# Moving ScalarE's evictions behind the next exponential, with two score pairs in every attention block

## The diff under test

Four things. Scores alternate between the two pairs in every block. Everything else that attention needs goes through bank 7 in every block; between the blocks banks 2, 3 and 7 are still used in turn. ScalarE follows its own list, `scalar_order`, in which an eviction placed inside attention comes after the next exponential. The last two pieces of `mod` move from the stretch between blocks 0 and 1 into the filler of block 1. Also, a group that is half done is completed before an output transpose (`ot`), since both now need bank 7.

```diff
@@ -197,6 +197,8 @@
         kv = nx and gb + 1 != BATCH2
         if nx:
             out += [(("x", gb + 1, kc), 0.6) for kc in range(8)]
+        if gb == 1:
+            out += [(("mod", jj), 3.6) for jj in (10, 11)]
         for tt in range(4):
             if gb > 0:
                 out += [(("wo", gb - 1, tt, h, p), 0.87) for h in range(2) for p in range(2)]
@@ -233,7 +235,7 @@
                     out += [("qkT", gb, tt - 1, 1)]
             out += [("qkT", gb, 3, 1)]
         if gb == 1:
-            out += [("mod", N_EARLY + 4 + i) for i in range(4)]
+            out += [("mod", jj) for jj in (8, 9)]
         out += [("ot", gb - 1, 3)]
         return out
 
@@ -262,6 +264,9 @@
                 if h > 0 and kt == min(2, nkt - 3):
                     out += [("finB", gb, h - 1)]
                 if h > 0 and kt == min(5, nkt - 1):
+                    if work and work[0][0][0] in ("q", "k", "v", "wo") and work[0][0][-1] == 1:
+                        out += [work[0][0]]
+                        spent += work.pop(0)[1]
                     out += [("ot", gb, h - 1)]
         return out + [item for item, _ in work]
 
@@ -285,6 +290,26 @@
         plan += attention(gb)
     plan += [("finA", LAST, 3), ("finB", LAST, 3), ("ot", LAST, 3)]
 
+    def scalar_order():
+
+        out, held, inside = [], [], False
+        for it in plan:
+            if it[0] == "score":
+                inside = True
+            elif it[0] == "value":
+                out += [it] + held
+                held = []
+            elif it[0] == "finA" and it[2] == 3:
+                out += held + [it]
+                held, inside = [], False
+            elif inside:
+                held += [it]
+            else:
+                out += [it]
+        return out
+
+    act_plan = scalar_order()
+
     def order_b(on_tr, on_ffn, on_y, on_ln):
 
         for blk in range(NGB):
@@ -309,11 +334,16 @@
         last_on[bk] = g
 
     turn = 0
-    inside_last = False
+    inside = False
+    pair1_users = {}
     for it in plan:
         kind = it[0]
-        if kind == "score" and it[1] == LAST:
-            inside_last = True
+        if kind == "score" and it[2:] == (0, 0):
+            inside = True
+            pair1_users[it[1]] = [last_on[2], last_on[3]]
+        if kind == "finA" and it[2] == 3:
+            inside = False
+            last_on[2] = last_on[3] = ("exp", it[1], 3, nkt_of(it[1]) - 1)
         if kind in ("x", "sv", "ot", "qkT"):
             gs_ = [it]
         elif kind in ("u", "s", "q", "k", "v") and it[3] == 0:
@@ -325,14 +355,15 @@
         else:
             continue
         for g in gs_:
-            give(g, 7 if inside_last else (2, 3, 7)[turn % 3])
+            give(g, 7 if inside else (2, 3, 7)[turn % 3])
             turn += 1
-    pair1_users = [last_on.get(2), last_on.get(3)]
     for n in range(8):
         give(("wo", LAST, n // 2, n % 2), n % 4)
 
     def free(g):
 
+        if g[0] == "exp":
+            return "Pt", g[1:]
         return {"x": "hT", "u": "uT", "s": "gsv", "q": "ropeq", "k": "ropek", "v": "V", "qkT": "qkTev",
                 "sv": "catsgu", "wo": "ywo", "ot": "catatt", "mod": "modev"}[g[0]], g
 
@@ -346,7 +377,7 @@
     p_order = list(p_no)
 
     def pair_of(gb, kt):
-        return kt % 2 if gb == LAST else 0
+        return kt % 2
 
     def prev_exp(gb, h, kt, back):
 
@@ -482,13 +513,13 @@
             q0 = q0_of(gb, kt)
             pair = pair_of(gb, kt)
             sb0 = 2 * pair
-            if (gb, h, kt) == (LAST, 0, 1):
-
-                for g in pair1_users:
+            if (h, kt) == (0, 1):
+
+                for g in pair1_users[gb]:
                     name, key = free(g)
                     pe.wait_ge(sem(name), at(name, key))
             else:
-                p = prev_exp(gb, h, kt, 2 if gb == LAST and (h, kt) != (0, 0) else 1)
+                p = prev_exp(gb, h, kt, 1 if (h, kt) == (0, 0) else 2)
                 if p is not None:
                     pe.wait_ge(sem("Pt"), at("Pt", p))
             if (h, kt) == (0, 0):
@@ -743,7 +774,7 @@
                 o_out(gb, 3, 1)
                 o_out(gb, 3, 2)
 
-        for it in plan:
+        for it in act_plan:
             kind, args = it[0], it[1:]
             if kind == "x":
                 x(*args)
```

## The computation

```python
h = x * (1.0 + scale1) + shift1
proj = h @ w_in                       # q, k, v, u and s columns, 512 each
attn_out = _diff_attention(proj[..., :o1], proj[..., o1:o2], proj[..., o2:o3], ...)
sgu_out = _spatial_gating(gelu(proj[..., o3:]), ...)
mix = concatenate([attn_out, sgu_out], axis=-1) @ w_o
x = _layernorm(ALPHA * x + gate1 * mix, ln1_g, ln1_b)
h2 = x * (1.0 + scale2) + shift2
x = _layernorm(ALPHA * x + gate2 * swiglu(h2), ln2_g, ln2_b)

# _diff_attention: 4 heads, each with two softmaxes over 64 features
s = einsum('bhcqd,bhckd->bhcqk', qi, k);  s = where(kpos <= qpos, s, min)
p = softmax(s, axis=-1);  a = p[:, :, 0] - lam * p[:, :, 1]
o = einsum('bhqk,bhke->bhqe', a, v);  return rmsnorm(o, subln_g) * (1 - lam_init)
```

## Baseline

| what | before |
|---|---|
| time, median of 3 runs | 2155.25 us (2153.5 to 2156.43) |
| the profiled execution's own time, and its span | 2150.33 us, 2149.3 us |
| TensorE matmul (PE) busy, share of the span | 1798.1 us, 84% |
| VectorE (DVE) busy | 925.3 us, 43% |
| ScalarE (ACT) busy | 654.3 us, 30% |
| exponentials, line 732 | 320, 284.5 us busy |
| score matmuls, line 500, idle ahead of them | 180.5 us, of it 178.6 us for line 732 |
| value matmuls, line 522, busy; idle ahead of them | 196.5 us; 15.9 us |

### One profiled run, no edit

How to read it: one execution, slowest core, us unless ns; L and a number is a source line. 1 busy time by engine, 2 the same in 40 slices (tenths; PEclk the granted TensorE clock), 3 DMA queues, 4 the chain that set the end, 5 groups by cost and what they waited for, 6 DMA issues and landing times.

```text
span 2149.3 us, 28612 instructions; the slowest of 8 cores (2136.7 to 2149.3 us)
## 1 busy us (share of the span) xinstructions
PE 1798.1 (84%) x10464; PEld 891.6 (41%) x10464; DVE 925.3 (43%) x1878; ACT 654.3 (30%) x1029; POOL 221.1 (10%) x208
## 2 busy tenths in 40 slices
PE   0678577777778878777886899999999999999998
PEld 0344334433444343343443344444444444444443
DVE  1235265443254756534455426162524334252625
ACT  0244244444555343444563111111111111111110
POOL 1202111001001111100222201010000000010101
PEclk9999798887799989989998899999999999999999
DMA  9965410100110211110475943020111102020201
GB/s 176 181 111 67 79 51 29 69 30 20 60 40 20 99 46 53 40 50 20 86 102 122 207 83 108 1 97 22 69 49 57 62 28 90 11 108 10 89 1 59
DMA packets 89052, 145.21 MB, mean 68 GB/s; under 512 B 22099, under 2 KB 59219, under 8 KB 88918
## 3 DMA queue, kind: packets, MB, share of 16 engines
q1 hardware_dynamic: 31670, 106.16, 14.2%
q0 software_dynamic: 57248, 37.23, 13.4%
HBM read 147.04 MB, written 33.55 MB: 84 GB/s over the span
## 4 chain that ended last, share of the span: by engine, by line
PE 73%; ACT 8%; DVE 6%; issue 6%; DMA 4%; POOL 2%; another core or an unknown queue 0%; DVEq 0%; ACTq 0%; SPq 0%; POOLq 0%
PE pair L603 14%; PE pair L598 14%; PE bank L615 14%; ACT P L732 6%; PE bank L522 6%; PE pair L425 5%; PE pair L500 4%; PE bank L425 3%; PE pair L468 3%; DMA w_in_sb<-w_in 2%; PE bank L468 2%; DMA kT<-ada_w 2%; PE bank L563 1%; PE pair L397 1%; PE pair L505 1%
## 5 line engine op out<-in xcount | busy, mean ns | idle before, releaser
L732 ACT ACTIVATE P<-pair 128x1024 bf16<-128x1024 f32 (+1 forms) x320 | 284.5, 894 | 180.3 <-PE pair L500 119.9
L598 PE MATMUL pair<-h2T,wg_sb 128*128 128x512 bf16 x1408 | 333.2, 379 | 4.2 <-DVE ytmp L866 4.2
L603 PE MATMUL pair<-h2T,wu_sb 128*128 128x512 bf16 x1408 | 333.8, 380 | 0.0
L1060 DVE TENSOR_TENSOR gT<-pair,sg 128x512 bf16<-128x512 f32 x176 | 121.0, 691 | 440.7 <-PE pair L603 440.7
L615 PE MATMUL bank<-wd_sb,gT 128*128 128x512 bf16 x1408 | 308.6, 379 | 0.0
L789 ACT ACTIVATE sg<-pair 128x512 f32<-128x512 f32 x176 | 105.1, 597 | 558.0 <-PE pair L598 558.0
L500 PE MATMUL pair<-qT,kT 64*128 64x512 bf16 (+3 forms) x640 | 123.7, 378 | 180.5 <-ACT P L732 178.6
L522 PE MATMUL bank<-V,P 128*128 128x129 bf16 x2176 | 196.5, 235 | 15.9 <-ACT P L732 15.1
L598 PEld LDWEIGHTS pair<-h2T,wg_sb 128*128 128x128 bf16 x1408 | 137.7, 98 | 170.7 <-issue 4.9
L603 PEld LDWEIGHTS pair<-h2T,wu_sb 128*128 128x128 bf16 x1408 | 138.2, 98 | 167.2 <-issue 2.1
L615 PEld LDWEIGHTS bank<-wd_sb,gT 128*128 128x128 bf16 x1408 | 137.8, 98 | 159.8
(11 more groups left out here) (156 smaller groups left out, 1797.2 us busy)
## 6 DMA issues: line engine op xcount, KB each, us to landing
xbuf<-x SPq DMA_DIRECT2D x64, 512.0 KB, 5.2
y<-xbuf SPq DMA_DIRECT2D x32, 512.0 KB, 2.6
xt<-y SPq DMA_DIRECT2D x32, 512.0 KB, 4.5
xr<-y SPq DMA_DIRECT2D x32, 512.0 KB, 3.5
y<-xr SPq DMA_DIRECT2D x32, 512.0 KB, 2.6
wg_sb<-w_gate POOLq DMA_DIRECT2D x11, 512.0 KB, 16.8
wu_sb<-w_up POOLq DMA_DIRECT2D x11, 512.0 KB, 20.6
wd_sb<-w_down POOLq DMA_DIRECT2D x11, 512.0 KB, 34.4
```

Source lines behind the costliest of these rows:

```text
L598: mm = pe.matmul(banks[bg][:, :], wg[f // 2][:, kc, (f % 2) * 128:(f % 2 + 1) * 128], h2T[:, kc, :], start=(kc == 0), stop=(kc == 7))
L603: mm = pe.matmul(banks[bu][:, :], wu[f // 2][:, kc, (f % 2) * 128:(f % 2 + 1) * 128], h2T[:, kc, :], start=(kc == 0), stop=(kc == 7))
L732: a = act.activation(out=Pt[n % 3][:, :, q0:512], in_=pairs[pair_of(gb, kt)][:, :, q0:512], func=AF.Exp, scale=0.125)
L1060: i = v.tensor_tensor(out=gT[:, f, :], in0=banks[2 * (f % 2) + 1][:, :], in1=sg[f % 2][:], op=ALU.mult)
```

## On the chip

The edit cost 5.0% of the run time.

The changed kernel takes 2263.55 us (median of 4 runs, 2261.55 to 2268.08) against 2155.84 us (4 runs, 2153.5 to 2159.37) for the kernel before on the same chips: a ratio of 1.0501, 95% interval 1.0479 to 1.0524. It is 108 us, or 5%, slower. All eight cores are alike (spans 2246.5 to 2260.5 us). In many executions on these chips some cores, mostly one whole die, fell to a lower granted clock and took longer: such runs are left out of all times and ratios, and a trace is read, where nothing else is said, on a core that was not affected.

What follows compares the result with a forecast made beforehand. The prediction took scores waiting for exponentials in attention (178.6 us) as the bound. Gains of 125 and 10 us less 60 us for the shared bank gave 75 us, hence 2080 us, 3.5% less, range 2045 to 2125 us.

Steps and rivals of the forecast that it cites:

- What bounds the kernel before: In attention, TensorE loses most to scores waiting for the exponential before, often behind filler evictions; 178.6 us.
- At most steps: In attention, the wait ending last at most steps is a score's for the exponential before; 135 of 320 steps cited.
- The change removes both causes: Attention, mainly blocks 0 to 6: scores wait two exponentials back, exponentials run during values and filler; some 125 us removed.
- the pace of the last block: Block 7, already with two pairs, shows the pace to expect: 31 exponentials in 50 us against 36 in 100 us.
- 10 us from the moved mod pieces: Of the 16.3 us wait for the ada_w piece, about 10 us come back, since attention now runs meanwhile.
- two groups in five at a net 0.55 us, about 60 us: Attention's about 280 filler groups share one bank; two in five wait for an eviction, costing about 60 us.
- The 1.5 us that the prediction took as the full price: Average wait for an eviction where filler groups follow directly in one bank, taken from block 7; up to 1.7 us.
- The deduction to 0.55 us: Each wait for the shared filler bank was lowered to net 0.55 us by setting freed exponential time against it.
- The rival that took the full 1.5 us for two groups in five: Filler queues on the one bank behind VectorE's long operations: 170 us outweighs 135 us, about 2190 us; slower given 0.10.
- That blocks 0, 1, 4 and 5, with 16 or 32 exponential steps each for the filler of a whole block, gain least and pay most: In these blocks, with much filler per step, the exponentials' gain is least and the shared bank's cost greatest; no size given.
- the way to end slower: Filler groups queue on the one bank behind VectorE's long operations in attention; 170 us, about 2190 us; slower given 0.10.

## Afterwards

### Why the prediction was wrong

The prediction gave 2080 us with 0.86 for faster; the kernel takes 2263.55 us, 5.0% longer than before, and outside its range of 2045 to 2125 us.

**The main cause.** All of attention's filler goes through one PSUM bank, and TensorE waits after two groups in three until the bank has been read. With a second filler bank and everything else as changed, the kernel took 2054.2 us, 209 us less. With the single bank put alone into the kernel before, it took 2403.3 us, 247 us more. And with ScalarE's new order, the time was 1974 us with three filler banks and one score pair, and 2268.6 us with one of each, 295 us more (the last two `mod` pieces moved with it). The Trainium skill (Perfetto Trace Analysis, Matmuls) says that independent matmul groups should rotate through different banks, so that the reading of one overlaps the matmuls of the next; the runs agree, at a price here of 247 and 295 us.

**What bounds the kernel before: right.** The prediction said that scores waiting for exponentials (178.6 us) are what TensorE loses in attention, and that filler evictions ahead of the exponential are part of it. Moving the evictions alone, on the kernel before, gave 182 us, with that wait down to 46.6 us. "At most steps" was too much: the wait stood at 135 of 320.

**"The change removes both causes", the single score pair and the order, some 125 us: right for the order, the size too small, and the pair hardly a cause.** The waits of scores and values for exponentials fell from 193.7 to 22.8 us, by 171 us. But the new order does nearly all of it. With one pair put back the changed kernel took 2268.6 us, the same within the interval. In the old order, with one filler bank, the second pair was worth more, 38 us together with the moved mod pieces (2403.3 to 2365.7 us). The prediction took the pace of the last block, 31 exponentials in 50 us, as what two pairs give. That block has 15 groups of filler for 64 exponentials, where block 3 has 31; and with the new order and one pair block 3 made 31 exponentials in 50 us too.

**10 us from the moved mod pieces: right in kind.** The 16.3 us wait of TensorE for a piece of the weights `ada_w` is gone from the waits. No run moved these pieces alone, so what that gave in time is not shown.

**The step that failed: "two groups in five at a net 0.55 us, about 60 us" for the shared bank.** Measured: 238.3 us, in 200 waits of 1.2 us each, for about 300 groups, so two groups in three and not two in five; 23.9 us of such waits were there before. The 1.5 us that the prediction took as the full price was read from one row of the last block (4.5 us in 3 waits); all such waits of that block, 8.1 us in 7, average 1.2 us, the same as after the change, and they met 7 of its 15 groups. The deduction to 0.55 us, for exponential time freed meanwhile, had no row under it: 0.95 us at 112 groups is 106 us, and of the 178.6 us of waits 125 had been counted as gain already, which leaves 54, so about half of the discount was credited twice. The rival that took the full 1.5 us for two groups in five, 170 us, was closer in its cost, and gave 2190 us.

**A term that was missing: the clock.** Attention became 116.1 us longer (1023.4 to 1139.5). Only 47.4 of that is more idle time (238.6 to 286.1): 171 and 16 us of waits went, 214 came for the bank and 19 for the first scores of blocks. The other 68.7 us are busy time of the same matmuls (784.8 to 853.4), at a granted clock of 0.85 instead of 0.89. In the block with the largest loss, the first one of the second sequence, 551 matmuls took 109.4 us at 0.81 where 552 took 93.6 at 0.94. These clocks are means over stretches at the two levels, 1.2 and 2.4 GHz. The Trainium skill (TensorE: Matmul & The Clock Gate, A second HAM failure mode: psum-queue depth-cycling) tells of a kernel that cycles through PSUM banks, where short idle times between groups of matmuls make the clock go back and forth between its two levels. The traces agree in direction: over the kernels run here, idle shares of attention of 14, 17, 22, 23, 25, 25, 28 and 30% go with clocks of 0.96, 0.92, 0.89, 0.89, 0.85, 0.85, 0.80 and 0.80. That the idle time brings the clock down is inferred from this order; no run changed the one without the other.

**That blocks 0, 1, 4 and 5, with 16 or 32 exponential steps each for the filler of a whole block, gain least and pay most: right.** They lost 36, 22, 49 and 32 us; block 3, with 64 steps, gained 25, and blocks 2, 6 and 7 stayed within 2 us.

**What the wait is made of.** The prediction named VectorE's long operations, ahead of its reads of the bank, as the way to end slower. With the first layer norm cut to 16 columns, VectorE had 110 us less work in attention, the waits for its reads fell from 157.4 to 107.8 us and the kernel took 2195.3 us, 68 us less. So the queue is a part, with waits of up to 7.6 us. The larger part is the plain round trip, from the last matmul over a read that starts at once to the next matmul: an input transpose waits 0.96 us on average (26.9 us in 28) for a read by ScalarE that is itself 0.78 us long. An estimate for all 200 waits, from the start times in the trace of the changed kernel: up to 67 of the 238.3 us are VectorE starting a read late (54 waits), 25 us are ScalarE reading its part of a q or k group ahead of VectorE, and some 146 us are reads that started at once.

### What to carry to other kernels

Before giving two banks to a second buffer of one stream, count what the other streams lose: every group of matmuls in a single bank pays the reader's latency and its place in that engine's order, here 1.2 us for two groups in three. Where a wait has two possible causes, the order of an engine's instructions and the number of buffers, try the order first: it costs no memory, and here it gave 182 us alone, while the second pair, added to it, gave nothing clear of the noise. And where removed waits are credited to an estimate, don't use them again as a discount on the new ones, and let added idle time also cost clock.

### What was not expected of the hardware

The same 5550 or so matmuls of attention were busy between 724.2 us (clock 0.96, with ScalarE's new order alone) and 894.4 us (clock 0.80, the changed kernel with ScalarE in the old order), 170 us apart. Between the fastest and the slowest attention part (844.9 us with ScalarE's new order alone, 1276.1 us with one filler bank alone) lie 431 us, of which 265 are idle time and 166 are longer matmuls. In these traces waits on TensorE go with a loss of more than their own length.
